# Negated attention scores, and the causal mask as an identity product on TensorE

## What was changed

The weights of the query norm are multiplied by -1/8 once, so that every score comes out negated and already scaled. Masks hold 2 to the power of 100 where they held -1e30, maxima become minima, and the exponential takes -1 as its scale and the minimum itself as its bias. The operation that made the bias falls away; so does the guard of the row sums in the prompt's attention and in the decode's scale step (there the copy into one tile goes too). In the prompt's attention the mask is no longer added by VectorE: behind the scores TensorE multiplies an identity by the mask, both copied once into the rounded type (`eyer`, `causr`), and accumulates onto the last 128 columns.

```diff
@@ TensorE, scores of a wide step
-                mm = pe.matmul(PS[:, 2 * br + g2, 0:(qt + 1) * P], qTr[lo:hi, R * p + r, qt * P:qt * P + P],
-                               KTb[lo:hi, br, p, 0:(qt + 1) * P], start=True, stop=True)
+                pe.matmul(PS[:, 2 * br + g2, 0:(qt + 1) * P], qTr[lo:hi, R * p + r, qt * P:qt * P + P],
+                          KTb[lo:hi, br, p, 0:(qt + 1) * P], start=True, stop=False)
+            for g2 in range(2):
+                mm = pe.matmul(PS[:, 2 * br + g2, qt * P:qt * P + P], eyer[:, :], causr[:, :], start=False, stop=True)
             mm.then_inc(a_s, 1)
@@ TensorE, scores of a narrow pair
-                                   start=True, stop=True)
+                              start=(br == 0), stop=False)
+            for g2 in range(2):
+                both = PS[:, 2 * (u % 2) + g2, :].rearrange("p (r w) -> p r w", r=2)[:, :, qt * P:qt * P + P]
+                mm = pe.matmul(both, eyer[:, :], causr[:, :].unsqueeze(1).to_broadcast([P, 2, P]), start=False, stop=True)
@@ ScalarE, exponentials of a wide step (narrow and decode alike)
-                act.activation(PB[:, v % 4, g2, 0:W], PS[:, 2 * br + g2, 0:W], ACT.Exp, bias=hst[:, v % 4, 2 + g2:3 + g2],
-                               scale=SCALE, accum_out=hst[:, v % 4, 4 + g2:5 + g2]).then_inc(a_ex, 1)
+                act.activation(PB[:, v % 4, g2, 0:W], PS[:, 2 * br + g2, 0:W], ACT.Exp, bias=hst[:, v % 4, g2:g2 + 1],
+                               scale=-1.0, accum_out=hst[:, v % 4, 4 + g2:5 + g2]).then_inc(a_ex, 1)
@@ VectorE, once, ahead of the keys' squares
+        link(dve.tensor_scalar(hgain[:, 0, :], hgain[:, 0, :], -SCALE, None, ALU.mult))
@@ VectorE, once, ahead of the gate reduction
+        link.put(dve.tensor_copy(eyer[:, :], ident))
+        link.put(dve.tensor_copy(causr[:, :], late[:, C_CAUS:C_CAUS + P]))
@@ VectorE, a wide step (narrow pairs alike)
-            link(dve.tensor_tensor(d, d, late[:, C_CAUS:C_CAUS + P].unsqueeze(1).to_broadcast([P, 2, P]), ALU.add))
-            link(dve.tensor_reduce(st[:, 0:2], S2[:, :, 0:(qt + 1) * P], AX.X, ALU.max))
-            dve.tensor_scalar(st[:, 2:4], st[:, 0:2], FLOOR, -SCALE, ALU.max, ALU.mult).then_inc(a_mx, 1)
+            dve.tensor_reduce(st[:, 0:2], S2[:, :, 0:(qt + 1) * P], AX.X, ALU.min).then_inc(a_mx, 1)
...
-            link(dve.tensor_scalar(f, hst[:, v % 4, 4:6], 1e-30, None, ALU.max))
-            dve.reciprocal(f, f).then_inc(a_f, 1)
+            dve.reciprocal(hst[:, v % 4, 6:8], hst[:, v % 4, 4:6]).then_inc(a_f, 1)
@@ VectorE, decode
-            link(dve.tensor_tensor(small[:, 0, 1:3], small[:, 1, 0:2], small[:, 1, 2:4], ALU.max))
-            dve.tensor_scalar(small[:, 0, 3:6], small[:, 0, 0:3], FLOOR, -SCALE, ALU.max, ALU.mult).then_inc(d_mx, 1)
+            dve.tensor_tensor(small[:, 0, 1:3], small[:, 1, 0:2], small[:, 1, 2:4], ALU.min).then_inc(d_mx, 1)
...
-            link.put(dve.tensor_tensor(f[:, 1:3], small[:, 0, 6:8], small[:, 0, 8:10], ALU.add))
-            link(dve.tensor_copy(f[:, 0:1], small[:, 0, 10:11]))
-            link(dve.tensor_scalar(f, f, 1e-30, None, ALU.max))
-            link(dve.reciprocal(f, f))
+            link(dve.tensor_tensor(f[:, 1:3], small[:, 0, 6:8], small[:, 0, 8:10], ALU.add))
+            link.put(dve.reciprocal(f[:, 1:3], f[:, 1:3]))
+            link(dve.reciprocal(f[:, 0:1], small[:, 0, 10:11]))
```

More of the change, by code:

```diff
@@ L35 @@
 SCALE = HD ** -0.5
-NEG = -1e30
-FLOOR = -1e29
+FAR = 2.0 ** 100
+CEILING = 1e29
 CW = 256
@@ L81, in shape_constants @@
     late[:, C_BONE:C_BONE + P] = p // HD == j // HD
-    late[:, C_CAUS:C_CAUS + P] = np.where(j <= p, 0.0, NEG)
+    late[:, C_CAUS:C_CAUS + P] = np.where(j <= p, 0.0, FAR)
     n = np.arange(NCMP)
@@ L85, in shape_constants @@
         ok = SUB * n[None, :] + 2 * SUB - 1 <= qt * P + p
-        late[:, C_CMP + qt * NCMP:C_CMP + (qt + 1) * NCMP] = np.where(ok, 0.0, NEG)
+        late[:, C_CMP + qt * NCMP:C_CMP + (qt + 1) * NCMP] = np.where(ok, 0.0, FAR)
     t = p % TS
-    late[:, C_WIN:C_WIN + TS] = np.where(np.arange(TS)[None, :] > t, 0.0, NEG)
+    late[:, C_WIN:C_WIN + TS] = np.where(np.arange(TS)[None, :] > t, 0.0, FAR)
     row = np.arange(P)
@@ L91, in shape_constants @@
         ok = (k32[None, :] // TS == 2 * bp + p // 64) & (k32[None, :] % TS <= t)
-        late[:, C_NEW + bp * TD:C_NEW + (bp + 1) * TD] = np.where(ok, 0.0, NEG)
+        late[:, C_NEW + bp * TD:C_NEW + (bp + 1) * TD] = np.where(ok, 0.0, FAR)
         tok = (2 * bp + row // 64) * TS + row % TS
@@ L211, in build_program @@
     sel_v, sel_b = at("sel_v", A_X, [P, TD], F32R), at("sel_b", A_V + 38912, [P, TD], F32R)
+    eyer = at("eyer", A_X + C_SEL * 4, [P, P], F32R)
+    causr = at("causr", A_X + (C_SEL + P) * 4, [P, P], F32R)
     rsb = at("rsb", A_X + C_LATE * 4 + 1792, [P, T])
@@ L1794, in block_exps @@
             act.wait_ge(b_sh, j + 1)
-            act.activation(e, e, ACT.Exp, scale=SCALE).then_inc(b_ex, 1)
+            act.activation(e, e, ACT.Exp, scale=-1.0).then_inc(b_ex, 1)
         cmp_rows(0, 0)
@@ L1848, in narrow_exps @@
                     act.activation(probs_at(2 * u + br, g2)[:, 0:W], PS[:, 2 * (u % 2) + g2, 2 * P * br:2 * P * br + W], ACT.Exp,
-                                   bias=hstn[:, u % 2, 1, j:j + 1], scale=SCALE,
+                                   bias=hstn[:, u % 2, 0, j:j + 1], scale=-1.0,
                                    accum_out=hstn[:, u % 2, 2, j:j + 1]).then_inc(a_ex, 1)
@@ L1914, in d_exps @@
                                                    (2 * W, NCMP, PS[:, 6, 2 * TD:2 * TD + NCMP], 0))):
-                act.activation(PD[:, c0:c0 + n], src, ACT.Exp, bias=small[:, 0, 3 + row:4 + row], scale=SCALE,
+                act.activation(PD[:, c0:c0 + n], src, ACT.Exp, bias=small[:, 0, row:row + 1], scale=-1.0,
                                accum_out=small[:, 0, 6 + j:7 + j]).then_inc(d_ex, 1)
@@ L2469, in block_maxima @@
             dve.wait_ge(b_ms, 2 * j + 2)
-            link(dve.tensor_reduce(top, ecmp[j][:, :, 0:NCMP], AX.X, ALU.max))
-            dve.tensor_scalar(top, top, FLOOR, None, ALU.max).then_inc(b_mx, 1)
+            link(dve.tensor_reduce(top, ecmp[j][:, :, 0:NCMP], AX.X, ALU.min))
+            dve.tensor_scalar(top, top, CEILING, None, ALU.min).then_inc(b_mx, 1)
         def block_sums(j):
@@ L2593, in narrow_maxima @@
             S4 = PS[:, 2 * (u % 2):2 * (u % 2) + 2, :].rearrange("p g (r w) -> p g r w", r=2)
-            d = S4[:, :, :, qt * P:qt * P + P]
             dve.wait_ge(a_s, WSTEPS + u - WIDE + 1)
-            link(dve.tensor_tensor(d, d, late[:, C_CAUS:C_CAUS + P].unsqueeze(1).unsqueeze(1).to_broadcast([P, 2, 2, P]), ALU.add))
-            link(dve.tensor_reduce(st[:, 0, :].rearrange("p (g r) -> p g r", g=2), S4[:, :, :, 0:(qt + 1) * P], AX.X, ALU.max))
-            dve.tensor_scalar(st[:, 1, :], st[:, 0, :], FLOOR, -SCALE, ALU.max, ALU.mult).then_inc(a_mx, 1)
+            dve.tensor_reduce(st[:, 0, :].rearrange("p (g r) -> p g r", g=2), S4[:, :, :, 0:(qt + 1) * P], AX.X,
+                              ALU.min).then_inc(a_mx, 1)
         def narrow_sums(u):
@@ L2650, in d_maxima @@
             link(dve.tensor_tensor(v, v, late[:, C_NEW + bp * TD:C_NEW + (bp + 1) * TD].unsqueeze(1).to_broadcast([P, 2, TD]), ALU.add))
-            link.put(dve.tensor_reduce(small[:, 1, 2:4], v, AX.X, ALU.max))
-            link.put(dve.tensor_reduce(small[:, 0, 0:1], PS[:, 6, 2 * TD:2 * TD + NCMP], AX.X, ALU.max))
+            link.put(dve.tensor_reduce(small[:, 1, 2:4], v, AX.X, ALU.min))
+            link.put(dve.tensor_reduce(small[:, 0, 0:1], PS[:, 6, 2 * TD:2 * TD + NCMP], AX.X, ALU.min))
             if mid is not None:
                 d_keys(mid, 0, 1)
-            link(dve.tensor_reduce(small[:, 1, 0:2], PS[:, 4:6, :], AX.X, ALU.max))
-            link(dve.tensor_tensor(small[:, 0, 1:3], small[:, 1, 0:2], small[:, 1, 2:4], ALU.max))
-            dve.tensor_scalar(small[:, 0, 3:6], small[:, 0, 0:3], FLOOR, -SCALE, ALU.max, ALU.mult).then_inc(d_mx, 1)
+            link(dve.tensor_reduce(small[:, 1, 0:2], PS[:, 4:6, :], AX.X, ALU.min))
+            dve.tensor_tensor(small[:, 0, 1:3], small[:, 1, 0:2], small[:, 1, 2:4], ALU.min).then_inc(d_mx, 1)
         def d_scale(bp):
```

9 lines of the change are left out of this document (3 added, 6 removed).

## What the kernel has to compute

```python
def masked_softmax(s, mask):
    s = jnp.where(mask, s, -jnp.inf)
    m = jnp.max(s, axis=-1, keepdims=True)
    m = jnp.where(jnp.isfinite(m), m, 0.0)
    e = jnp.where(mask, jnp.exp(s - m), 0.0)
    return e / jnp.maximum(jnp.sum(e, axis=-1, keepdims=True), 1e-30)

def win_attend(q_rot, q_pos, kv, k_pos):
    kp, qp = k_pos[None, :], q_pos[:, None]
    mask = (kp <= qp) & (kp > qp - WINDOW) & (kp >= 0)
    s = jnp.einsum('btgrd,bsgd->btgrs', q_rot, kv[:, :, 0]).astype(jnp.float32) * ATTN_SCALE
    p = masked_softmax(s, mask[None, :, None, None, :])
    return jnp.einsum('btgrs,bsgd->btgrd', p.astype(kv.dtype), kv[:, :, 1])

def nsa_mixer(xn, pos, w_in, q_norm, w_out, branches):
    ...
    q_n = rmsnorm(q, q_norm)
    o_cmp, o_slc, o_win = branches(q_n, rope(q_n, pos))
    ...
```

## Baseline

| | us |
|---|---|
| median of 3 runs | 1566.75 (1564.89 to 1566.8) |
| the profiled execution | 1566.44 |
| its span, first to last instruction | 1564.7 |
| PE busy in the span | 1523.3 (97%) |
| DVE busy | 1070.6 (68%) |
| ACT busy | 643.0 (41%) |
| POOL busy | 94.5 (6%) |
| prompt attention, first scores to the last heads | 929.1 to 1079.4 |

### One profiled run, no edit

How to read it: one execution, slowest core, us unless ns; L and a number is a source line. 1 busy time by engine, 2 the same in 40 slices (tenths; PEclk the granted TensorE clock), 3 DMA queues, 4 the chain that set the end, 5 groups by cost and what they waited for, 6 DMA issues and landing times.

```text
span 1564.7 us, 31194 instructions
## 1 busy us (share of the span) xinstructions
PE 1523.3 (97%) x12766; PEld 1438.9 (92%) x12766; DVE 1070.6 (68%) x1669; ACT 643.0 (41%) x1111; POOL 94.5 (6%) x155
## 2 busy tenths in 40 slices
PE   7999999999999999999999999998899999999998
PEld 6999999999999999999999756776699999999998
DVE  5337754358877869755266779977667969678952
ACT  6335321233323324334344666666453324333421
POOL 0000000000000000000000125453000000000000
PEclk9999999999999999999999999999999999999999
DMA  5248322332232323232324522104442222323231
GB/s 169 81 150 268 108 68 75 99 106 82 68 103 73 122 92 101 65 108 81 108 87 148 154 65 98 56 2 136 136 108 82 86 79 93 120 70 121 71 108 70
DMA packets 135819, 157.14 MB, mean 100 GB/s; under 512 B 11802, under 2 KB 119634, under 8 KB 135282
## 3 DMA queue, kind: packets, MB, share of 16 engines
q1 hardware_dynamic: 135618, 155.42, 31.4%
q10 hardware_dynamic: 80, 0.02, 0.0%
HBM read 149.58 MB, written 14.16 MB: 105 GB/s over the span
## 4 chain that ended last, share of the span: by engine, by line
PE 85%; DVE 9%; ACT 4%; issue 1%; POOL 0%; DMA 0%; DVEq 0%; SPq 0%; ACTq 0%
PE PS L718 40%; PE PS L957 21%; PE PS L748 10%; PE PS L1148 2%; PE PS L1231 2%; PE PS L1246 2%; PE PS L755 1%; DVE wl L1964 1%; PE PS L1203 1%; PE PS L1111 1%; PE PS L912 1%; ACT PD L1915 1%; PE PS L1214 1%; DVE hst L2573 1%; ACT PB L1838 1%
## 5 line engine op out<-in xcount | busy, mean ns | idle before, releaser
L1468 ACT ACTIVATE wh<-raw 128x2048 fp32r<-128x2048 f32 (+2 forms) x90 | 143.5, 1594 | 226.9 <-PE PS L718 140.1
L1964 DVE TENSOR_TENSOR wl<-raw,wh 128x2048 fp32r<-128x2048 f32 (+2 forms) x90 | 170.1, 1890 | 59.0 <-ACT wh L1468 58.9
L2018 DVE TENSOR_TENSOR hT<-PS,hT 128x544 f32<-128x544 f32 (+1 forms) x104 | 75.1, 722 | 134.7 <-PE PS L718 134.1
L957 PE MATMUL PS<-opL,whA 128*128 128x272 f32 x512 | 148.6, 290 | 0.0
L957 PE MATMUL PS<-opH,whA 128*128 128x272 f32 x512 | 147.7, 289 | 0.3 <-DVE wlB L2271 0.3
L957 PE MATMUL PS<-opH,wlA 128*128 128x272 f32 x512 | 147.7, 288 | 0.0
L718 PE MATMUL PS<-act0h,wh 128*128 128x272 f32 x640 | 133.5, 290 | 0.4 <-DVE sg L2163 0.4
L718 PE MATMUL PS<-act0l,wh 128*128 128x272 f32 x640 | 132.3, 288 | 0.0
L718 PE MATMUL PS<-act0h,wl 128*128 128x272 f32 x640 | 132.2, 288 | 0.0
L748 PE MATMUL PS<-wh,act0h 128*128 128x256 f32 x448 | 128.4, 287 | 0.0
L748 PE MATMUL PS<-wh,act0l 128*128 128x256 f32 x448 | 126.4, 282 | 0.0
(11 more groups left out here) (404 smaller groups left out, 3910.9 us busy)
## 6 DMA issues: line engine op xcount, KB each, us to landing
raw<-in_ffn_w_gate SPq DMA_DIRECT2D x44, 512.0 KB
raw<-in_ffn_w_up SPq DMA_DIRECT2D x44, 512.0 KB
raw<-in_a_w_in SPq DMA_DIRECT2D x32, 512.0 KB
raw<-in_ffn_w_down SPq DMA_DIRECT2D x64, 256.0 KB
raw<-in_a_w_out SPq DMA_DIRECT2D x16, 512.0 KB
crows<-in_cache_kv_cmp SPq DMA_DIRECT2D x32, 256.0 KB, 2.9
cache<-in_state_kv_win SPq DMA_DIRECT2D x8, 1024.0 KB, 7.5
out_kv_win_sample<-in_state_kv_win SPq DMA_DIRECT2D x8, 1016.0 KB
```

What stands on the lines that cost most here:

```text
L957: mm = pe.matmul(PS[:, bank, 0:HALF], w, X[:, x, k, :], start=(k == 0 and not last and X is opH), stop=(k == 3 and last))
L1468: act.activation(wh[:, rs, 0:kn, :], raw[:, rs, 0:kn, :], ACT.Copy).then_inc(w_hi, 1)
L1964: dve.tensor_tensor(wl[:, rs, 0:kn, :], raw[:, rs, 0:kn, :], wh[:, rs, 0:kn, :].bitcast(F32), ALU.subtract).then_inc(w_ready, 1)
L2018: dve.tensor_tensor(h, psum_u(s, mt), h, ALU.add).then_inc(free[s], 1)
```

## A guess before measuring

TensorE was taken as the bound, with VectorE causing only small stalls; +8 +3.1 -0.9 -1.0 = +9.2 us on the profiled 1566.44, plus 0.3 for the median, gave 1576.0 us, with an 8-in-10 range of 1568 to 1582.

## On the chip

Run time went up by 0.66%.

The changed kernel takes **1575.09 us**, median of 6 runs (1573.21 to 1580.85), against 1566.65 us for the kernel before on the same chip. The ratio is 1.0066, with a 95% interval of 1.0048 to 1.0083: slower, by more than the 0.2% that can be told from no change. The forecast was 1576.0. The profiled execution took 1574.77 us; from here on its times are compared with the profiled one of before.

The account below looks back on a forecast made before the run.

Parts of the forecast that it names:

- first scores to first weighing: Before the wide stretch: adds and scalings leave the chain PE waits on, 1.3 us, less 0.4 for added products: -0.9 us.
- wide pairs: Thirteen scores iterations from 946.40 to 1021.70: five at 512 keys +0.8 each, eight at 384 +0.5 each: +8 us.
- narrow pairs: Pairs at 256 and 128 keys, with the first ones, the change between them and the tail: +3.1 us in sum.
- decode: Decode attention: the last scaling leaves the chain of each of four maxima, and one scale step's wait goes: -1.0 us.
- The bound: Prompt's attention: PE bounds at 512 keys with about 0.1 us of slack; at 384 VectorE lengthens a pair by 0.36 us.
- The price on PE: Added blocks and products on TensorE cost 0.87 us per wide pair (0.69 to 1.19) and 0.40 per narrow pair.
- At 384 the stall goes: Wide pairs at 384 keys: the 0.36 us stall vanishes, so 4.64 + 0.87 = 5.51 us against 5.00.
- The 0.4 us that the added products were to eat: Ahead of 946.40: added products take back 0.4 of the 1.3 us that VectorE's removed adds and scalings give.
- third rival: The clock: a half-speed stretch disappears (-1.7 us) or another comes (+1.7), giving 1574 or 1578 us; chance 0.07.
- The 1 us of cover: First compression product: VectorE finishes 1 us before TensorE, hiding the two new copies, which would otherwise cost 0.4 us.
- The first: Rival: VectorE's time counts, added blocks' fixed price hides under PE's waits; 4.88 us at 384 keys, 1564 us; chance 0.14.
- The second: Rival: added blocks cost the high end, 0.23 us a block and 0.125 a product: 1581 us; chance 0.12.

Follow-up runs that it names:

- experiment 3: The changed kernel with both steps' scores together in a wide pair and the four identity products behind them in one block: 1574.18 us, ratio 1.0041.
- experiment 5: The changed kernel with every identity product issued twice in its block: 1585.18 us, ratio 1.0115.
- experiment 7: The changed kernel with the mask added by VectorE again and identity products of only 32 columns kept on TensorE: 1579.24 us, ratio 1.0074.
- Experiment 4: The changed kernel with each head's mask product split in two of 64 rows, 128 and 64 columns, without change of array shape: 1567.23 us, ratio 0.9997.
- experiment 1: The changed kernel without identity products, the mask again added by VectorE and the negation kept: 1559.44 us, ratio 0.9956.
- experiment 2: The changed kernel without the negation, with maxima, scaling and guards as before and the identity products kept: 1579.53 us, ratio 1.0080.
- experiment 8: The changed kernel with identity and mask kept in full precision (fp32), each identity product in two passes: 1594.75 us, ratio 1.0178.

## Looking back

### Why the prediction held, and where it didn't

From stage starts in the two profiles, in us of span:

| step | predicted | measured |
|---|---|---|
| up to the first scores | 0 | -0.6 |
| first scores to first weighing | -0.9 | -1.4 |
| wide pairs | +8 | +10.15 |
| narrow pairs | +3.1 | +1.4 |
| decode | -1.0 | -0.9 |
| after it | 0 | -0.4 |
| sum | +9.2 | +8.3 |

**The bound.** Right. At 512 keys TensorE had little slack, 0.1 us in every other pair: scores start at 956.52, 962.49, 968.56 and 974.53 in the trace of before, 5.97 and 6.07 apart in turn, and the negation alone makes every period 5.96. The prediction took 6.07 for all of them. It also read the wide pairs as without a pause on PE, where the earlier trace rows has 38.33 busy of 39.35 us in the second stretch.

**The price on PE.** The mechanism was right and the sizes close for the whole, with one term mis-sized. Cutting the scores block costs 2 x 1.06 less 1.91, or 0.21 us (taken as 0.23). An identity block costs 0.37 (taken as 0.32): its fixed 0.15 was right, but its second product was taken at 0.059, by its columns, and costs 0.11, like a transpose. Together 0.94 against 0.87 a wide pair; the period of 6.9 came out. In a narrow pair 0.44 against 0.40. Experiments 3 and 5 split the 0.94: a wide pair now changes the array's shape three times more than before, and at 0.17 each (0.34 for two in experiment 3) that is some 0.51; the four products at 0.11 each are 0.44. So the changes of shape are about half of the price. The other half is the products' own, and most of it is not their columns: experiment 7 saves only 0.08 a pair with a quarter of them. Experiment 4 agrees: without a change of shape 0.40 is left. The Trainium skill, "TensorEngine Tiling (Array Packing)" (Key Properties), has the rule that a change of tiling mode drains the engine. These runs agree that such a change costs time, by the 0.34 us that two changes fewer give back. The other section of the Trainium skill that the prediction draws on, "TensorE: Matmul & The Clock Gate" (Back-to-back issue gap), has 56 ns at 128 columns for an isolated gap and about 81 ns for a stream of products that each load weights. Here each product that experiment 5 adds takes 110 ns, more than either.

**384 keys: the step that missed.** "At 384 the stall goes" was wrong. It falls from 0.36 to 0.16 in the changed kernel and in experiment 1 alike; in the changed kernel ScalarE's copy, for which it waits, waits for TensorE's own transposes. The base was 4.78, not 4.64, and the price 0.93, not 0.87: 5.71 instead of 5.51. Six steady periods at 384 keys together give +4.2 (0.69 each on average), two in the change from 512 to 384 keys +0.8 and +0.9, and five at 512 keys +4.3 (0.85 each): 10.15 in all, the measured term, where 8 x 0.5 and 5 x 0.8 were predicted.

**The start.** PE's wait of 0.82 us at the first weighing is gone. The row of the changed kernel carries no idle time:

```profile
944.46 0.77 PE L1253 MATMUL PS<-PTs,kvtok 128*64 128x128 f32 x10
...
1035.73 0.55 PE L1238 MATMUL PS<-cst,PB 128*128 128x128 f32 x3 [1.44 <-ACT PTs L1876]
```

The 0.4 us that the added products were to eat was not eaten. With only the adds gone (experiment 2) or only the scalings (experiment 1) the stage is shorter by 0.56 and 0.59 us, with both by 1.36.

**Narrow pairs.** The second row above answers the other one of the earlier trace rows: the stall at the first narrow pairs fell from 1.80 to 1.44, about as predicted. But the half-clock stretch that followed it is gone. The four pairs there take 15.87 us instead of 17.07, where +0.55 was predicted; the 1.75 between fits the third rival's -1.7, which came true beside the forecast. The four steady pairs at 256 keys cost +1.75 (predicted +1.6). At 128 keys the block price and VectorE's relief cancel, as predicted: 2.47 before and after, and without the products 2.25 to 2.30 (experiment 1).

**Decode and small operations.** -0.9 for -1.0. The new copies were to be covered, and they are not. They push VectorE's later work back by 0.27 us (860.79 to 861.06), and the first compression product now waits for VectorE, where before it waited 0.66 us for ScalarE:

```profile
860.79 0.22 DVE L2454 CAST eyer<-cst 128x128 fp32r<-128x128 f32 x1
...
865.10 0.51 PE L1150 MATMUL PS<-rowsP,W 128*128 128x160 f32 x2 [0.82 <-DVE qTn L2426]
```

From the start of TensorE's block ahead of it to this product 4.77 us pass (860.33 to 865.10), where 4.49 passed before (861.19 to 865.68) and in experiment 1, which has no copies. The 1 us of cover that the prediction counted on was not there: it costs 0.28. All the same the first scores come 0.6 us earlier than before, by a gain ahead of this block that nothing here explains.

**The rivals.** The first (VectorE's time counts, 1564) would have shown 4.88 at 384 keys; it is 5.71. The second took 0.125 a product and 0.23 a block; measured are 0.11 and 0.15. The third came true in one of its two forms, a half-clock stretch fewer. The forecast held within 1 us because the underestimate of 2.1 in the wide pairs and the clock's 1.75 nearly cancel. That the span came so close is luck; that it rose by the wide pairs' blocks is not.

### What to carry to other kernels

Before moving elementwise work onto the matrix engine as a small product, read what shape the neighbours use: here four products on the whole array between products on half of its rows, 0.24 us by their columns, cost 0.94, about half for the changes of shape and half for the products themselves, and 32 columns cost nearly what 128 did. The same product cut into the neighbours' shape cost less than half. An engine that is over 90% busy need not be the bound: what it would give back is only the stall that it causes, and of a stall of 0.36 us ask what the instruction waited for waits for itself. Run the halves of a change apart: one half here was worth -7 us (some 2.5 of them the clock's), and the other hid it.

### What the runs showed that was not expected

The granted clock falls to 0.50 (1.2 of 2.4 GHz) in single stretches of 3.4, 6.8 or 10.2 us, and where they fall differs between kernels that do the same work up to there. The stage from the first compression products to the first scores takes 63.42 us before and after, where such a stretch ends ahead of it. In experiments 3, 4, 7 and 8, where it reached into the stage, it takes 65.1 to 65.7, as this window of experiment 3 shows for the stage and the stretch:

```profile
865.95:931.03 65.08, 63.32 (x352) 45.04 (x353) 48.25 (x120) 41.70 (x70) 8.22 (x12) 0.97 0.25 74
866.00:869.40 3.40, 3.40 (x15) 3.36 (x16) 0.80 (x2) 0.82 (x2) 0.00 (x0) 0.50 0.86 234
```

That is 1.7 to 2.3 us that says nothing of the edit, as large as the terms disputed here. The stretch at the first narrow pairs, which followed a stall of 1.80 us before, is absent in the traces of all nine other kernels, also in experiment 1, where the stall is still 1.60. Why a stretch falls earlier or later, or not at all, stays open; it was not tried, and each kernel has one trace. Periods, which are free of it, told the experiments apart within 0.1 us in nearly all cases, where the totals missed by up to 10.
